# Reordering the tail of the mixer stage in a two-layer hybrid decoder: RG-LRU tail, transposes and weight splits ahead of the output projection

### What does this kernel compute?

```python
for l in range(DEPTH):
    h = rms_norm(h_res, norm_mix[l])
    u = h @ w_in[l]
    y_a = mla_mixer(u[..., :o1], ...)
    y_b = nsa_mixer(u[..., o1:o2], ...)      # compressed, selected and windowed branches
    y_c = rglru_mixer(u[..., o2:o3], ...)    # h_t = a_t h_(t-1) + b_t, times gelu(gate)
    y_d = ssd_mixer(u[..., o3:], ..., group_norm[l, 3])
    g = group_norm[l]
    y = jnp.concatenate([rms_norm(y_a, g[0]), rms_norm(y_b, g[1]), rms_norm(y_c, g[2]), y_d], axis=-1)
    h_res = h_res + y @ w_out[l]
    h = rms_norm(h_res, norm_ffn[l])
    f = swiglu(h, ...) if l % 2 == 0 else moe_ffn(h, ...)
    h_res = h_res + f
return rms_norm(h_res, norm_final)
```

### Which lines change?

It moves work within the programs of three engines and alters no arithmetic. On DVE the RG-LRU tail (product, scans, gating) and the split of unit p+10 come at n == 7, before the norm of the SSD output; the norm's reciprocal and the last RG-LRU product come at n == 8; the splits of p+11 and of output 1 come later. The two masks of the compressed branch and one convolution change places. On ACT the high parts of outputs 0 and 1 come at n == 8, around the square root, and unit p+13 is split after the high part of output 3, where it was before. On PE the ones-product and the transpose of SSD's output come ahead of projection 0, and NSA's transpose comes after both token blocks' first products of projection 2, where it was after one.

```diff
--- before.py
+++ after.py
@@ -824,7 +824,7 @@
                     order = [(tb, low, (half,)) for tb in range(TB) for half in range(2) for low in (False, True)] \
                         if last else [(tb, low, (0, 1)) for low in (False, True) for tb in range(TB)]
                     for tb, low, halves in order:
-                        if i == 2 and not low and tb == 1:
+                        if i == 2 and low and tb == 0:
                             turn_output(1)
                         w = parts_of(p, p, i, low).rearrange("p (k n) -> p k n", k=2)
                         for half in halves:
@@ -856,10 +856,10 @@
                         ssd_products()
                     if n == 7:
                         turn_output(0)
+                    if n == 8:
+                        lru_square()
                         turn_output(2)
-                    if n == 8:
                         project_output(0)
-                        lru_square()
 
                 for i in (1, 2, 3):
                     project_output(i)
@@ -1452,10 +1452,6 @@
 
 
                 for n in range(len(AJ) + 1):
-                    if n == 7:
-                        act.wait_ge(ssd_vec, 4 * l + 4)
-                        for tb in range(TB):
-                            mean_square(5 * l + 2, 2 + tb, yd[:, tb, :], GW, junk[:, 1, :])
                     if n < len(AJ):
                         exps(n)
                     if n >= 1:
@@ -1494,16 +1490,20 @@
                         act.wait_ge(lru_vec, 5 * l + 3)
                         act.activation(lb[:, :, :], lb[:, :, :], ACT.Sqrt).then_inc(lru_act, 1)
                     if n == 7:
-                        for i, q in enumerate(W_OUT_ORDER[0:2]):
-                            act.wait_ge(dve_took, mark["yT", l, 2 if q == 3 else q])
-                            act.activation(yT_hi[:, 2 * i:2 * i + 2, :], yT[:, 2 * i:2 * i + 2, :], ACT.Copy)\
-                                .then_inc(yT_hi_ready, 1)
-                    if n == 8:
-                        split(p + 11)
+                        act.wait_ge(ssd_vec, 4 * l + 4)
+                        for tb in range(TB):
+                            mean_square(5 * l + 2, 2 + tb, yd[:, tb, :], GW, junk[:, 1, :])
+                    if n == 7:
                         act.wait_ge(lru_vec, 5 * l + 4)
                         act.activation(lt1[:, :, :], lgate[:, :, :], ACT.Square, scale=GW ** -0.5).then_inc(lru_act, 1)
+                    if n == 8:
+                        act.wait_ge(dve_took, mark["yT", l, 0])
+                        act.activation(yT_hi[:, 0:2, :], yT[:, 0:2, :], ACT.Copy).then_inc(yT_hi_ready, 1)
                         act.wait_ge(lru_vec, 5 * l + 5)
                         act.activation(lrstd[:, :], lrstd[:, :], ACT.Sqrt).then_inc(lru_act, 1)
+                        act.wait_ge(dve_took, mark["yT", l, 2])
+                        act.activation(yT_hi[:, 2:4, :], yT[:, 2:4, :], ACT.Copy).then_inc(yT_hi_ready, 1)
+                        split(p + 11)
 
 
                 act.wait_ge(o_ready, 2 * l + 2)
@@ -1517,14 +1517,13 @@
                         continue
                     if i == 3:
                         split(p + 12)
-                    if i == 3:
-                        split(p + 13)
                     if q == 2:
                         act.wait_ge(yT_ready, l + 1)
                     else:
                         act.wait_ge(dve_took, mark["yT", l, q])
                     act.activation(yT_hi[:, 2 * i:2 * i + 2, :], yT[:, 2 * i:2 * i + 2, :], ACT.Copy)\
                         .then_inc(yT_hi_ready, 1)
+                split(p + 13)
 
 
                 filled0 = list(fills)
@@ -2039,7 +2038,6 @@
                         take_bank(dve.tensor_scalar(nacs[:, :, :], b[:, 0:TB * SSD_H].rearrange("p (t h) -> p t h", t=TB),
                                                     -1.0, None, ALU.mult))
 
-                        mask_cmp(4)
                         for hp in range(2):
                             b = filled()
                             for i in range(2):
@@ -2055,14 +2053,14 @@
                             take_bank(ins)
                         signal(dve.tensor_copy(flag[:, 0:1], ones[:, 0:1]), "ssd_vec", ssd_vec)
                     if n == 2:
+                        signal(conv(xbc, xraw, "scw", "scb", 6, 4, 6), "ssd_conv", ssd_conv)
                         b = filled()
                         take_bank(dve.tensor_copy(ckv[0:NC, :], b[0:NC, 0:2 * HD]))
                         signal(dve.tensor_copy(flag[:, 0:1], ones[:, 0:1]), "cmp", cmp_ready)
-                        signal(conv(xbc, xraw, "scw", "scb", 6, 4, 6), "ssd_conv", ssd_conv)
+                    if 1 <= n <= len(AJ) and AJ[n - 1][0] == "cmp":
+                        mask_cmp(n - 1)
                     if n >= 2:
                         outputs(n - 2)
-                    if n == 5:
-                        mask_cmp(5)
 
                     if n == 0:
 
@@ -2139,6 +2137,16 @@
                             else:
                                 signal(ins, "yn", yn_ready)
                     if n == 7:
+                        dve.wait_ge(lru_act, 5 * l + 3)
+                        link(dve.scalar_tensor_tensor(out=lb[:, :, :], in0=lb[:, :, :], scalar=0.5, in1=lt1[:, :, :],
+                                                      op0=ALU.mult, op1=ALU.mult))
+                        for i in range(2):
+                            link(dve.tensor_tensor_scan(la[:, i, :], lt2[:, i, :], lb[:, i, :], 0.0, ALU.mult, ALU.add))
+                        signal(dve.scalar_tensor_tensor(out=lgate[:, :, :], in0=lgate[:, :, :], scalar=0.5, in1=la[:, :, :],
+                                                        op0=ALU.mult, op1=ALU.mult), "lru_vec", lru_vec)
+                        split(p + 10)
+                        turned_output(0)
+                    if n == 8:
                         dve.wait_ge(rstd_ready, 8 * l + 5)
                         r0 = 4 * (5 * l + 2) + 2
                         for tb in range(TB):
@@ -2148,24 +2156,11 @@
                                 link(ins)
                             else:
                                 signal(ins, "yn", yn_ready)
-                        turned_output(0)
-                        turned_output(3)
-                    if n == 8:
-                        split_output(0)
-                        split(p + 10)
-                        split_output(1)
-                        dve.wait_ge(lru_act, 5 * l + 3)
-                        link(dve.scalar_tensor_tensor(out=lb[:, :, :], in0=lb[:, :, :], scalar=0.5, in1=lt1[:, :, :],
-                                                      op0=ALU.mult, op1=ALU.mult))
-                        for i in range(2):
-                            link(dve.tensor_tensor_scan(la[:, i, :], lt2[:, i, :], lb[:, i, :], 0.0, ALU.mult, ALU.add))
-                        signal(dve.scalar_tensor_tensor(out=lgate[:, :, :], in0=lgate[:, :, :], scalar=0.5, in1=la[:, :, :],
-                                                        op0=ALU.mult, op1=ALU.mult), "lru_vec", lru_vec)
-                        split(p + 11)
                         b = filled()
                         take_bank(dve.tensor_scalar(lrstd[:, :], b[:, 0:S], EPS, None, ALU.add))
                         signal(dve.tensor_copy(flag[:, 0:1], ones[:, 0:1]), "lru_vec", lru_vec)
-                    if n == 9:
+                        split_output(0)
+                        turned_output(3)
                         dve.wait_ge(lru_act, 5 * l + 5)
                         link(dve.reciprocal(lrstd[:, :], lrstd[:, :]))
                         for i in range(2):
@@ -2176,8 +2171,10 @@
                                 link(ins)
                             else:
                                 signal(ins, "yT", yT_ready)
-
-
+                        split_output(1)
+
+
+                split(p + 11)
                 split_output(2)
                 dve.wait_ge(rstd_ready, 8 * l + 6)
                 r0 = 4 * (5 * l + 3)
```

### What did one profiled run look like?

The page is one execution under the profiler, slowest core; times in us unless marked ns, Lnnn a source line. Parts: engine busy times, 40 slices in busy tenths (PEclk is TensorE's granted clock), DMA queues, the critical chain, the costliest instruction groups (busy, mean ns, idle before and its releaser), DMA issues.

```text
span 1548.2 us, 20148 instructions
## 1 busy us (share of the span) xinstructions
PE 1502.9 (97%) x7391; PEld 1260.6 (81%) x7391; DVE 1242.7 (80%) x1296; ACT 1007.4 (65%) x928; POOL 78.0 (5%) x115
## 2 busy tenths in 40 slices
PE   8998999999999899999999999999999999999996
PEld 6987788888798778878888888888888888888885
DVE  6878654455567879998888988898889889889986
ACT  6466544433446557777777777777777777777764
POOL 3101000000000020000000000000000000000000
PEclk9988999999998899999999999999999999999998
DMA  9702755555440139999999999999999999999991
GB/s 321 233 1 75 233 188 174 188 192 188 164 162 1 55 130 380 395 385 357 396 389 350 394 395 346 394 396 347 394 396 344 395 396 343 396 397 344 394 397 55
DMA packets 189820, 444.23 MB, mean 287 GB/s; under 512 B 9697, under 2 KB 15982, under 8 KB 189758
## 3 DMA queue, kind: packets, MB, share of 16 engines
q1 hardware_dynamic: 185206, 427.81, 75.2%
q0 software_dynamic: 4528, 15.58, 3.8%
q10 hardware_dynamic: 24, 0.01, 0.0%
HBM read 435.51 MB, written 7.86 MB: 286 GB/s over the span
## 4 chain that ended last, share of the span: by engine, by line
PE 91%; DVE 5%; ACT 2%; issue 1%; DMA 0%; SPq 0%; POOL 0%; POOLq 0%; DVEq 0%; ACTq 0%
PE bank L440 27%; PE bank L441 26%; PE bank L439 26%; PE bank L570 2%; PE bank L496 2%; PE bank L573 1%; PE bank L719 1%; DVE work L1972 1%; PE bank L676 1%; PE bank L691 1%; PE bank L934 0%; DVE work L1912 0%; DMA work<-in_nsa_cmp_pe_dram 0%; PE bank L601 0%; DVE w_lo L1746 0%
## 5 line engine op out<-in xcount | busy, mean ns | idle before, releaser
L1746 DVE TENSOR_TENSOR w_lo<-ring,w_hi 128x2048 fp32r<-128x2048 f32 x372 | 846.5, 2290 | 176.8 <-ACT w_hi L1309 175.9
L1309 ACT ACTIVATE w_hi<-ring 128x2048 fp32r<-128x2048 f32 x372 | 711.8, 1916 | 223.9 <-PE bank L439 223.1
L440 PE MATMUL bank<-w_hi,xT_hi 128*128 128x512 f32 x896 | 353.5, 394 | 0.5 <-DVE xT_lo L2340 0.5
L441 PE MATMUL bank<-w_hi,xT_lo 128*128 128x512 f32 x896 | 349.5, 390 | 0.0
L439 PE MATMUL bank<-w_lo,xT_hi 128*128 128x512 f32 x896 | 239.9, 389 | 0.0
L440 PE MATMUL bank<-w_hi,hidT_hi 128*128 128x512 f32 x560 | 220.8, 394 | 2.8 <-DVE hidT_lo L1753 2.8
L441 PE MATMUL bank<-w_hi,hidT_lo 128*128 128x512 f32 x560 | 218.4, 390 | 0.0
L439 PEld LDWEIGHTS bank<-w_lo,xT_hi 128*128 128x128 f32 x896 | 168.2, 188 | 35.5
L440 PEld LDWEIGHTS bank<-w_hi,xT_hi 128*128 128x128 f32 x896 | 168.3, 188 | 34.5 <-DVE xT_lo L2340 0.7
L441 PEld LDWEIGHTS bank<-w_hi,xT_lo 128*128 128x128 f32 x896 | 168.4, 188 | 33.8
L440 PE MATMUL bank<-w_hi,hT_hi 128*128 128x512 f32 (+2 forms) x384 | 149.5, 392 | 6.0 <-DVE hT_lo L1702 2.8
(11 more groups left out here) (373 smaller groups left out, 1311.8 us busy)
## 6 DMA issues: line engine op xcount, KB each, us to landing
ring<-in_moe_w_gate_dram SPq DMA_DIRECT2D x112, 1024.0 KB, 9.5
ring<-in_moe_w_up_dram SPq DMA_DIRECT2D x112, 1024.0 KB, 9.4
ring<-in_moe_w_down_dram SPq DMA_DIRECT2D x112, 1024.0 KB, 9.1
ring<-in_ffn_w_gate_dram SPq DMA_DIRECT2D x14, 1024.0 KB, 5.2
ring<-in_ffn_w_up_dram SPq DMA_DIRECT2D x14, 1024.0 KB, 5.1
ring<-in_ffn_w_down_dram SPq DMA_DIRECT2D x14, 1024.0 KB, 4.8
ring<-in_w_in_dram SPq DMA_DIRECT2D x12, 1024.0 KB, 6.2
ring<-in_w_out_dram SPq DMA_DIRECT2D x8, 1024.0 KB, 8.2
```

The source lines that it names most:

```text
L440: pe.matmul(o, x_hi, w, start=start, stop=False)
L441: return pe.matmul(o, x_lo, w, start=False, stop=False)
L1309: act.activation(w_hi[:, (base + at) % SPLIT, :], ring[:, i, :], ACT.Copy).then_inc(hi_ready, 1)
L1746: dve.tensor_tensor(w_lo[:, v, :], ring[:, (base + at) % RING, :], w_hi[:, v, :].bitcast(F32), ALU.subtract).then_inc(lo_ready, 1)
```

### How fast was the old version?

| what | value |
|---|---|
| median of 3 runs | 1548.47 us (1548.34 to 1549.77) |
| profiled execution, its own time | 1549.77 us |
| span of the profile | 1548.2 us |
| PE busy | 1502.9 us (97%) |
| DVE busy | 1242.7 us (80%) |
| ACT busy | 1007.4 us (65%) |
| chain that ended last | PE 91%, DVE 5%, ACT 2%, issue 1% |
| PE busy, 120 to 140 us | 14.64 of 20 us, granted clock 0.69 |
| PE busy, 140 to 160 us | 19.08 of 20 us, granted clock 0.96 |
| PE busy, 520 to 540 us | 16.67 of 20 us, granted clock 0.66 |
| PE busy, 540 to 560 us | 18.93 of 20 us, granted clock 1.00 |

### What was expected?

PE, 97% busy, was taken to bound the kernel. Projection 2 about 2.0 us late and 2.7 us at projection 3 made 4.7 us a layer, 9.4 in all, less what routing may hide: 1557.0 us, range 1551.0 to 1562.0.

### What happened to the run time?

New time over old: 1.0096, so slower.

The changed kernel takes 1563.17 us (median of 4 runs, 1562.36 to 1564.83) beside 1548.40 us for the kernel before (1547.50 to 1549.77). The ratio is 1.0096, with a 95% interval of 1.0079 to 1.0113, so 14.8 us are lost (12.2 to 17.5).

The account below looks back on a forecast made before the run.

Parts of the forecast that it names:

- The moved masks and convolution are worth 0.2 us or less.: On DVE, the new places of the two masks and one convolution: 0.2 us or less.
- Projection 0 late by 3.7 us for RG-LRU's tail and a split ahead of it: DVE does tail and 2.25 us split before projection 0's operands, so projection 0 starts about 3.7 us later.
- the turned bank: Ahead of projection 0: a turned bank moves behind, taken off the delay together with idle time, 1.3 us for both.
- 1.7 us given back between projections 0 and 2: Ones-product leaves (about 0.8 us), PE's 0.92 us wait for w_hi goes; projection 2 starts about 2.0 us late.
- 2.7 us for the last transpose and the last unit's parts: Transpose 1.8 us later, then ACT's w_hi (1.85) and DVE's w_lo (2.25) miss projection 3's start by some 2.7 us.
- The end of a mixer reaches the end of the kernel: Dense and expert stages keep PE full, so a microsecond won or lost at a mixer's end reaches the kernel's end.
- what layer 1's routing may hide: Layer 1: a deduction from the 9.4 us for both layers, 0.9 us (9.4 to 8.5).
- The way to the other side: Projection 0 starts when it does now; 0.8 and 0.92 us gained in both layers, 1545.1 us; chance 0.12 for faster by over 0.2%.

### Why the direction was right and the size was not

The prediction was slower by 8.5 us (1557.0, range 1551 to 1562); measured were 14.8 us, outside the range. Three costs of the change add up, as undoing them one by one and together shows:

| undone in the changed kernel | time, us | gives back |
|---|---|---|
| nothing | 1563.2 | |
| places of the two masks | 1556.3 | 6.8 |
| places of NSA's transpose and of the split of the last weight unit | 1558.9 | 4.3 |
| both of these | 1552.1 | 11.1 |
| left over the kernel before (1548.7): order of the RG-LRU tail, and the convolution's place | | 3.4 |

The two amounts of 6.8 and 4.3 us are uncertain by 3 to 4 us each. The traces of the changed kernel and of the kernel before, laid side by side, give the same three costs in us a layer, with other weights:

| step | predicted | layer 0 | layer 1 |
|---|---|---|---|
| second mask applied later, to DVE's start on the tail | 0.1 or less, not in the sum | 1.96 | 2.40 |
| RG-LRU tail and a split ahead of projection 0 | 3.7 | 3.40 | 3.42 |
| given back between projections 0 and 2 | -1.7 | -2.59 | -1.29 |
| last transpose and last unit's parts | 2.7 | 2.85 | 2.84 |
| lower clock behind PE's waits for them | none | 1.34 | 0.02 |
| sum | 4.7 | 6.96 | 7.39 |

**The step that failed: "The moved masks and convolution are worth 0.2 us or less."** This is the main cause of the miss. With the two masks alone put back the kernel took 1556.3 us, 6.8 less, and in the traces the second of them, which DVE now applies later, costs 1.96 and 2.40 us. The prediction counted its 0.22 us on DVE and not who waits for it. PE waits 1.41 us for it with nothing else in its queue that could go ahead, and behind that idle time its granted clock is at the lower level: pairs of SSD products start 0.43 us apart instead of 0.22, the last score products take 3.78 instead of 1.99 us, and DVE, which was the engine on the path, waits 0.90 and 0.66 us for them. That the clock is the price and not the wait is shown by a run that left the mask late and put three throw-away products into the wait: 1557.7 us, 5.4 us less, with full clock behind it, and on DVE only 0.24 us a layer of the mask's cost were left, which is its own time. The Trainium skill, page "TensorE: Matmul & The Clock Gate", section "What's actually happening", has the clock gated by how busy PE has been of late, with 1.2 GHz as the lower state; the trace agrees, 0.43 against 0.22 us for the same products. With the masks alone moved in the kernel before, the cost was 4.2 us, and DVE was 2.45 us late in both layers. So the mistake costs in the old order too; whether the new order makes it dearer (6.8 against 4.2 us) is not shown, as the difference is within the uncertainty.

**Projection 0 late by 3.7 us for RG-LRU's tail and a split ahead of it: right.** From DVE's outputs of attention step 5 (of 0 to 7) to projection 0 were 6.01 us (130.97 to 136.98) and are 9.41 (134.14 to 143.55), 3.4 more. With the 1.96 us from the mask the start is 5.36 us late. The agreement is in part luck: the four times that the prediction names for this step come to 4.35 us (2.8 for the tail, 2.25 for the split, 0.6 for the norm's bank, less 1.3 of idle time), and the turned bank that makes them 3.7 has no time of its own there.

**1.7 us given back between projections 0 and 2: right in kind.** Layer 0 gave back 2.59 us (16.86 us before, 14.27 after), layer 1 1.29 (16.60 and 15.31). The wait for the weights ahead of projection 2 went, as did the ones-product between the projections. The difference between the layers is projection 0 itself, which took 6.98 instead of 7.67 us in layer 0, with the lower clock for 7 of its matmuls instead of 10, and 8.04 instead of 7.40 us in layer 1; no sum by the order of work holds that.

**2.7 us for the last transpose and the last unit's parts: right for the chain, short for what follows.** From projection 2 to the first product with the low part of the last weights were 6.95 us and are 9.80, 2.85 more, with PE waiting 1.50 us for ACT's high part and 1.07 us for DVE's low part. The prediction gives the 2.7 us without the sum that leads to them. It left out that this idle time too can be followed by the lower clock: in layer 0 the rest of projection 3 took 6.03 instead of 4.69 us, 1.34 more, and in layer 1 4.70, no more than before. Of the six such places in three profiled kernels (the changed one, masks put back, wait filled) five were slow, with 6.0 to 7.5 us. Making only the high part earlier gave 1557.7 us, with the transpose still late; undoing both gave 1558.9. Their intervals overlap, so the times don't divide the cost among the two; by the trace of layer 0 the split is worth 2.5 us.

**The end of a mixer reaches the end of the kernel: right.** The 8.17 us by which layer 0 ended late stand unchanged at layer 1's start, 314 us further on. The prediction took off 0.9 us (9.4 to 8.5) for what layer 1's routing may hide; it hid nothing, as the last mixer ended 15.56 us late and the first expert product came 15.53 us late.

**The way to the other side** was that projection 0 starts no later, so that what is given back stays as gain. With masks and last unit in their old places the kernel took 1552.1 us, 3.4 over the kernel before, so the order on DVE costs more than it gives back. How these 3.4 us divide between that order and a clock that falls more often was not settled: the one profiled execution of that kernel was its fastest (1545.6 us), and its two mixers, from DVE's signal for the SSD products on, took 2.7 us longer than before.

### What carries over to other kernels?

When an operation of 0.2 us moves down a queue, ask what waits for it, and what that engine does next, before its own time is counted as its cost. An idle gap of TensorE may cost more than its length, or nothing: look at the products behind it, and whether their slow run ends up on another engine's path. Where the gap can't be closed, filling it with throw-away products tests what it costs; here it gave back 5.4 us. An operand's high part made early, while ACT is idle, was off the path here; made behind the last eviction it was on the path, together with DVE's low part.

### What did the runs show of the hardware?

Behind 1.41 us without a matmul the clock fell to the lower level within the next products, in both layers, in each of the four profiled kernels that have the late mask and an open wait. An idle time doesn't decide it by its length alone: in the kernel before, 1.68 us without a matmul stand ahead of the products of the second compressed step (L719), and these eight products have full clock (126.17, 1.07 us; they take 1.96 at the lower level). In layer 1 two kernels with the early mask have the same two short waits of 0.35 and 0.69 us ahead of the SSD products; with the masks alone undone the clock fell behind them (score products 3.78 us), with masks and last unit undone it did not (1.99 us).

Nor is the clock a matter of the kernel alone. In layer 0 the changed kernel and the one with the wait filled have the same programs up to the filling, and yet from the products with the transposed probabilities (L719 in the one, L722 in the other) to the scores of the next compressed step they took 15.45 us (98.37 to 113.82) and 13.83 us (98.57 to 112.40). In layer 1 the same products of the same PE program, back to back, ran at the lower level in the changed kernel (first fence) and at full clock with the masks undone (second):

```profile
508.67 0.63 PE L772 MATMUL bank<-ones,work 128*128 128x128 f32 x2
509.10 0.63 PE L773 MATMUL bank<-upper,work 128*128 128x128 f32 x2
509.53 0.64 PE L771 MATMUL bank<-upper,work 128*128 128x128 f32 x2
```

```profile
502.32 0.39 PE L773 MATMUL bank<-upper,work 128*128 128x128 f32 x2
502.54 0.39 PE L771 MATMUL bank<-upper,work 128*128 128x128 f32 x2
502.77 0.39 PE L772 MATMUL bank<-ones,work 128*128 128x128 f32 x2
```

From the products with the transposed probabilities (L719) to the scores of the next compressed step (L676) this stretch took 13.83 us (499.96 to 513.79) in the one and 9.26 us (497.34 to 506.60) in the other, though nothing in it waits for the second mask. It took 13.8 us in the kernel before too. That is 4.6 us of PE's time by clock alone, of which 3.1 reach DVE's signal behind it, and it fits the spread of up to 7.6 us among the executions of one variant. Whether the early masks have a part in it stays open: both traces with 9.3 us are of kernels with the masks put back. So a single trace of such a kernel may tell a mechanism, but not a gain of a few microseconds.
